# Weight loads that wait for the last transposed tile, in the steps without samples of a two-layer hybrid decoder

### What does this kernel compute?

```python
merged = gt[:, :, 0] * (ha @ w_proj_a) + gt[:, :, 1] * (hb @ w_proj_b) + gt[:, :, 2] * (hc @ w_proj_c)
h = layer_norm(ALPHA * x + merged @ w_o, ln1_g, ln1_b)
f = jnp.square(jax.nn.relu(h @ w_ff1)) @ w_ff2
out = layer_norm(ALPHA * h + f, ln2_g, ln2_b)
```

### What was edited?

In steps without samples GpSimd waits, ahead of the load of the second half of `w_ff2` of the first group, until the last tile of the first norm has been transposed into `T`. As GpSimd issues in order, all loads behind it wait too.

```diff
@@ -462,6 +462,8 @@
                 if k == NSTEP - 1 and g == 2:
                     continue
                 for h in range(2):
+                    if g == 0 and h == 1 and not has_samples(k):
+                        q.wait_ge(*at("h in T", k, n_tiles(k) - 1))
                     for qq in ((2, 3) if k == NSTEP - 1 and g == 3 else (g,)):
                         load_dunit(("wf2", k, qq, h), w_f2[l, qq * 1024:(qq + 1) * 1024, h * 512:(h + 1) * 512])
```

### Where does the old version spend its time?

The page is one execution under the profiler, slowest core; times in us unless marked ns, Lnnn a source line. Parts: engine busy times, 40 slices in busy tenths (PEclk is TensorE's granted clock), DMA queues, the critical chain, the costliest instruction groups (busy, mean ns, idle before and its releaser), DMA issues.

```text
span 2516.3 us, 38201 instructions; the slowest of 8 cores (2509.3 to 2516.3 us)
## 1 busy us (share of the span) xinstructions
PE 2462.4 (98%) x13804; PEld 1306.8 (52%) x13804; DVE 1199.1 (48%) x2105; ACT 709.3 (28%) x1308; POOL 271.4 (11%) x329
## 2 busy tenths in 40 slices
PE   6999999999999999899999999999999999998998
PEld 3666665555444444344456666655554444543443
DVE  3546327333744522633474662373348354155335
ACT  3223235111412222411241333251123122323132
POOL 2011100100011101010010110111001111000000
PEclk9999999999999999999999999999999999999999
DMA  9789538785986635667796872577669665357551
GB/s 131 106 135 173 83 49 108 121 108 75 186 140 76 78 68 73 96 96 103 112 189 105 133 116 56 85 106 103 90 96 194 82 83 75 68 82 97 67 84 67
DMA packets 368363, 257.62 MB, mean 102 GB/s; under 512 B 70178, under 2 KB 351010, under 8 KB 368148
## 3 DMA queue, kind: packets, MB, share of 16 engines
q0 software_dynamic: 286816, 190.48, 56.5%
q1 hardware_dynamic: 81364, 64.71, 10.3%
HBM read 399.67 MB, written 24.06 MB: 168 GB/s over the span
## 4 chain that ended last, share of the span: by engine, by line
PE 94%; DMA 2%; DVE 1%; ACT 1%; issue 1%; SPq 0%; POOL 0%; DVEq 0%; ACTq 0%; POOLq 0%
PE ps L497 92%; DMA T<-xctm 1%; DMA B<-x_p 1%; PE ps L614 1%; PE ps L690 1%; SPq L1357 0%; PE ps L515 0%; DVE stat L995 0%; ACT B L792 0%; DVE stage L1173 0%; ACT xctm L828 0%; ACT xctm L839 0%; ACT sm L784 0%; ACT stage L798 0%; ACT xccar L931 0%
## 5 line engine op out<-in xcount | busy, mean ns | idle before, releaser
L497 PE MATMUL ps<-T,ring 128*128 128x384 bf16 (+2 forms) x7040 | 1286.2, 338 | 20.4 <-DMA T<-xctm 17.4
L497 PEld LDWEIGHTS ps<-T,ring 128*128 128x128 bf16 x7040 | 685.4, 98 | 556.3 <-issue 28.0
L497 PE MATMUL ps<-ring,B 128*128 128x512 bf16 x2720 | 590.1, 379 | 0.8 <-issue 0.6
L497 PEld LDWEIGHTS ps<-ring,B 128*128 128x128 bf16 x2720 | 265.6, 98 | 321.3 <-issue 4.0
L497 PE MATMUL ps<-B,ring 128*128 128x384 bf16 (+2 forms) x1920 | 370.3, 338 | 0.0
L847 ACT ACTIVATE fa<-ps 128x512 f32<-128x512 f32 (+2 forms) x320 | 163.2, 513 | 604.5 <-PE ps L497 602.6
L1194 DVE TENSOR_TENSOR B<-fa,ps 128x512 bf16<-128x512 f32 (+2 forms) x320 | 185.3, 584 | 256.1 <-ACT fa L847 256.1
L1062 DVE TENSOR_TENSOR fb<-fa,ps 128x384 f32<-128x384 f32 (+1 forms) x160 | 93.5, 584 | 377.8 <-PE ps L497 377.5
L497 PEld LDWEIGHTS ps<-B,ring 128*128 128x128 bf16 x1920 | 187.9, 98 | 147.2
L808 ACT ACTIVATE fa<-ps 128x384 f32<-128x384 f32 (+2 forms) x240 | 123.1, 515 | 482.1 <-PE ps L497 367.8
L497 PE MATMUL ps<-ring,T 128*128 128x512 bf16 x1088 | 245.6, 383 | 9.4 <-DMA ring<-w_in 5.9
(11 more groups left out here) (106 smaller groups left out, 1158.3 us busy)
## 6 DMA issues: line engine op xcount, KB each, us to landing
ring<-w_in POOLq DMA_DIRECT2D x112, 512.0 KB, 9.0
ring<-w_ff POOLq DMA_DIRECT2D x64, 512.0 KB, 14.0
ring<-w_ff POOLq DMA_DIRECT2D x32, 1024.0 KB, 10.8
ring<-w_in POOLq DMA_DIRECT2D x16, 1024.0 KB, 10.7
hx<-R SPq DMA_DIRECT2D x17, 512.0 KB, 5.6
R<-hx SPq DMA_DIRECT2D x17, 512.0 KB, 6.5
ring<-w_proj_a POOLq DMA_DIRECT2D x16, 512.0 KB, 16.5
R<-x_p SPq DMA_DIRECT2D x16, 512.0 KB, 8.1
```

The source lines that it names most:

```text
L497: ins = engine.matmul(out, a, b, start=m == 0, stop=m == n - 1)
```

### What were the times without the change?

| what | before |
|---|---|
| time, median of 3 runs (lowest to highest) | 2522.4 us (2519.1 to 2653.33) |
| profiled execution: time / span of the slowest core | 2517.8 / 2516.3 us |
| TensorE matmul busy | 2462.4 us (98%) |
| VectorE, ScalarE, GpSimd busy | 1199.1 (48%), 709.3 (28%), 271.4 us (11%) |
| chain of waits: TensorE / DMA / transposes into T | 94% / 2% / 1% |
| TensorE idle before the matmuls that read T as the moving side | 20.4 us, of it 17.4 ended by a transpose into T |

### What was predicted before the run?

The prediction took TensorE (98% busy) to bound the kernel; 16.8 us of gaps plus 2.2 + 1.6 us of slower matmuls made 20.6, less 0.5 kept back: 20 us, so 2502 us, range 2494 to 2511.

### Faster or slower?

The edit saved 0.84% of the run time.

| what | before | after |
|---|---|---|
| time, median of 5 runs each | 2525.43 us | 2500.78 us |
| ratio after / before (95% interval) | | 0.9916 (0.9903 to 0.9929) |
| span of the profiled slowest core | 2516.3 us (core 1) | 2498.1 us (core 5) |
| mean of the 8 cores' spans in the profiled execution | 2513.0 us | 2493.7 us |
| TensorE waits for a transpose into T, that core | 17.4 us | 4.2 us |

The ratio leaves out the executions in which the cores of one die were slowed; the medians, here and in the experiments, do not, which is why they differ by 24.65 us while the ratio of 0.9916 on 2522.4 us makes 21.2 us (17.9 to 24.5 over its interval). The forecast was 2502 us, 20 us less.

A forecast was written before the change was run, and what follows sets the result against it.

The forecast's parts named there:

- The gaps close: Steps 1 and 3, between the first feed-forward group's two token blocks: TensorE's waits of 8.67 and 8.17 us vanish, 16.8 us.
- half microsecond kept back for a remaining wait: Taken off the forecast gain of 20.6 us for a wait that might remain: 0.5 us, leaving 20.
- The matmuls after the gaps come back to full speed: Second token block, steps 1 and 3: without a pause matmuls take 13.98 not 16.18 us, 12.23 not 13.83; 2.2 + 1.6 us.
- The held load comes in time: Second half of the feed-forward matrix, issued near 1052.3 instead of 1039.7, lands near 1063.3, needed near 1068.5; 5 us spare.
- The sum: Closed gaps and recovered matmul time in steps 1 and 3 together: 20.6 us, forecast as 20.
- The strongest way to be wrong: Held load stretches from 11.0 to 43 us; TensorE waits 27 us in each step, time near 2556 us.

### Why was the prediction right?

The main cause: in steps 1 and 3 three weight loads (2048 KB together, issued by GpSimd) were in the DMA queues at the same time as the last transposes of the normed tiles into T. These landed in 12.0 us instead of 3.1, and TensorE stood still for 8.67 and 8.17 us before the second token block. Holding the loads back until the last transpose has landed closes both gaps. That it is the loads' bytes was shown by moving only an eighth of them at the old time, with no wait: 2500.40 us, ratio 0.9914 to the kernel before, against 0.9916 with the change. That a later start alone does not help was shown by waiting for the sixth of the eight tiles: the loads started 6 us later, still beside the last two transposes, and the time was 2522.24 us, ratio 1.0003. Half of the bytes do little harm: with the 1024 KB half of the second matrix issued at its old time and only the two 512 KB units of the first matrix behind it held, the last transpose landed in 5.9 us, and the time was 2501.83 us, ratio 0.9922.

Point by point:

- The gaps close (16.8 us forecast). Right: both blocks run as 128 matmuls without a pause. The last two transposes took 3.4 us (median) against the 3.1 us taken from undisturbed ones; the half microsecond kept back for a remaining wait was not needed. The margin is thin: the last transpose was forecast to land 0.6 us before the first block ends (1052.2 and 1052.8) and did so by about 0.4 us on the profiled core.
- The matmuls after the gaps come back to full speed (2.2 + 1.6 us forecast). Right: the blocks behind the gaps took 16.18 and 15.56 us for 64 matmuls (the 56 of the forecast for step 3 were the part of the block inside the window that was read); now 64 of them are 27.79/2 = 13.90, so 2.28 + 1.66 = 3.9 us. The profile shows why: after the gap of 8.67 us the clock stood at 0.50 (1.2 GHz) for the first eight matmuls, which took 3.42 us. "TensorE: Matmul & The Clock Gate" of the Trainium skill, in its section on the clock gate, names 1.2 GHz as the level after idleness and 2.4 GHz as the busy one; the rows of this trace agree.
- The held load comes in time (lands near 1063.3, needed near 1068.5, 5 us spare). Right, with both ends 2 to 3 us later on the profiled core: 1066.2 and 1070.8, 4.6 us spare. That this margin is real and small was shown by releasing the load 10 us later still: TensorE then waits 6.81 and 5.83 us for it, and the time is 2516.37 us.
- The sum: 16.84 + 3.94 = 20.8 us by the rows; 21.2 us by the ratio (17.9 to 24.5).
- The strongest way to be wrong was that the held load, now issued close to others, stretches as the transposes had. It did not: 10.6 us, where it had taken 11.9 beside the transposes. The units behind it took 19.7 us, with some 28 us of output tiles to spare.

What the sum does not hold is the scatter from core to core in steps 0 and 2, whose programs are the same before and after: on the slowest core after, the third block of step 0 waited 3.40 us for its transpose, on the same core before 0.95 us, and the 64 matmuls behind the longer wait took 10.25 us instead of 7.57, at first with a granted clock of 0.50 (1.2 GHz). Step 0 lies ahead of the first place where the change acts. Core by core the sum of such waits after is between 0 and 4.2 us. The same loads stand beside the transposes there, three of which took 11.8 us (median) on that core before and 14.1 after; what holding the loads back would bring in these steps was not tried.

The Trainium skill's "DMA: Bandwidth & Descriptors" says in its "Rules for kernel authors", on overlapping a DMA with compute: "Issue the DMA early, do compute, wait on its semaphore late". In this case that holds only as far as nothing urgent shares the queues: issued 14.1 us after the start of the first block instead of 0.9, the same three loads made the kernel 0.8% faster.

### What carries over to other kernels?

A prefetch with slack that lands beside a short transfer on the critical path makes that transfer late; read the landing time of the short one with and without the bulk loads around it, and if it differs, hold the loads until it has landed. The bound on the other side is the first use: release time plus the load's landing time must stay ahead of it, and past that the engine waits (6.81 and 5.83 us here with the load released 10 us later still). Where that bound is tight, holding only a part of the bytes can do: here half of them gave a ratio of 0.9922 against 0.9916. Count the stretch at the lower clock that a gap can leave behind as part of the gap's price: here 2.28 us behind a gap of 8.67.

### What did the runs show of the hardware?

The sharing is uneven. Beside one another the transposes went from 3.1 to 12.0 us, four times as long, while the 1024 KB load took 11.9 us against 10.6 without them. The DMA queues of the kernel before in 1049:1062 (packets, MB, share of 16 engines; software_dynamic are the loads, hardware_dynamic the transposes):

```profile
q0 software_dynamic: 2292, 1.25, 73.5%
q1 hardware_dynamic: 2933, 0.73, 46.2%
```

A packet of the loads holds 1.25 MB / 2292 = 545 bytes, one of the transposes 249. "DMA: Bandwidth & Descriptors" of the Trainium skill says, under "Queues, rings and completion order", that each DMA engine takes turns between its queues packet by packet. No run here shows these turns: what this view counts as a packet need not be what the page means by one, and no run varied its size, so the mechanism stays open.

Also the issue of a transpose is slower while the loads are queued. The chain of waits of the kernel before (start, us):

```profile
1045.77 4.45 SPq L1357
...
1050.31 10.84 DMA T<-xctm
```

SyncE spent 4.45 us on the last transpose but one, against 1.22 us undisturbed, and so issued the last one at 1050.31 although its tile was ready at 1049.05: some 1.2 us of the gap came from there. With an eighth of the bytes these issues took 1.23 us.

Not every gap costs clock, and its length alone does not tell. With only the two 512 KB units held back, in step 1, one core waited 2.58 us and its next block ran at full speed (13.97 us, granted clock 1.00). Another core of the same execution waited 2.48 us, and its next block began at a granted clock of 0.56 and took 1.7 us longer:

```profile
1054.93 15.66 PE L499 MATMUL ps<-T,ring 128*128 128x512 bf16 x64 [2.48 <-DMA T<-xctm]
```

Behind the gaps of 8.67 and 8.17 us in the kernel before, and of 6.81 and 5.83 us with the load released 10 us later still, the matmuls were slower each time.
